# Half of the one-hot batches for spreading gates moved from VectorE to GpSimd

**Profiler page.** How to read it: one execution, slowest core, us unless ns; L and a number is a source line. 1 busy time by engine, 2 the same in 40 slices (tenths; PEclk the granted TensorE clock), 3 DMA queues, 4 the chain that set the end, 5 groups by cost and what they waited for, 6 DMA issues and landing times.

```text
span 534.7 us, 7106 instructions; the slowest of 8 cores (529.0 to 534.7 us)
## 1 busy us (share of the span) xinstructions
PE 400.3 (75%) x2377; PEld 208.1 (39%) x2377; DVE 358.4 (67%) x1093; ACT 181.3 (34%) x538; POOL 191.4 (36%) x178
## 2 busy tenths in 40 slices
PE   3449989988988799253553676858899877869993
PEld 1346556438982333010110232312455444435531
DVE  4752687544878999799999899984233332424485
ACT  1100172103136308052441745543534333433340
POOL 7900000000534336642424345238244453543401
PEclk9999899898897798775858679887799999989997
DMA  7999999999998998999999999939999999999961
GB/s 229 330 327 329 332 304 354 333 335 345 333 303 286 316 327 263 319 340 344 343 339 317 335 332 340 337 140 289 312 340 337 338 341 310 340 329 345 332 240 39
DMA packets 29413, 166.10 MB, mean 311 GB/s; under 512 B 8685, under 2 KB 9197, under 8 KB 10179
## 3 DMA queue, kind: packets, MB, share of 16 engines
q0 software_dynamic: 20976, 120.39, 67.4%
q1 hardware_dynamic: 7056, 45.04, 25.3%
q10 hardware_dynamic: 1344, 0.20, 0.2%
HBM read 195.73 MB, written 0.52 MB: 367 GB/s over the span
## 4 chain that ended last, share of the span: by engine, by line
DVE 35%; PE 32%; DMA 16%; issue 8%; ACT 6%; POOL 1%; POOLq 0%; SPq 0%; DVEq 0%; ACTq 0%
DMA w_out_then_wpq<-in_uv_dram,expert_u 8%; PE ps L796 6%; PE ps L834 6%; DVE w_in_then_mix_then_wpq L1218 5%; PE ps L696 5%; DMA w_ada_pieces<-in_w_ada_dram 4%; DVE z L1183 4%; DVE w_ada_pieces L1218 4%; DMA w_in_then_mix_then_wpq<-in_uv_dram,expert_u 4%; DVE early L1248 3%; DVE w_out_then_wpq L1218 3%; PE ps L754 3%; PE ps L915 3%; PE ps L659 2%; DVE early L1016 2%
## 5 line engine op out<-in xcount | busy, mean ns | idle before, releaser
L834 PE MATMUL ps<-w_out_then_wpq,diag 64*64 64x512 f32 x240 | 62.5, 715 | 22.2 <-ACT diag L452 16.9
L834 PE MATMUL ps<-w_in_then_mix_then_wpq,diag 64*64 64x512 f32 x352 | 59.7, 702 | 19.8 <-ACT diag L452 16.4
L834 PE MATMUL ps<-w_ada_pieces,diag 64*64 64x512 f32 x256 | 55.5, 709 | 24.4 <-ACT diag L452 22.7
L545 ACT ACTIVATE act_u<-hid 128x1 f32<-128x1 f32 x128 | 25.5, 199 | 128.0 <-DVE w_ada_pieces L1218 31.7
L438 POOL DMA_INDIRECT w_ada_pieces<-in_uv_dram,expert_u x34 | 37.3, 1097 | 80.9 <-DVE expert_u L1158 29.9
L438 POOL DMA_INDIRECT w_in_then_mix_then_wpq<-in_uv_dram,expert_u x45 | 51.4, 1142 | 41.4 <-PE ps L915 24.7
L438 POOL DMA_INDIRECT w_out_then_wpq<-in_uv_dram,expert_u x31 | 35.9, 1157 | 44.5 <-PE ps L834 17.9
L1016 DVE SCALAR_TENSOR_TENSOR early<-w_ada_pieces,c_act,early 128x1024 f32<-128x1024 f32 x29 | 37.3, 1286 | 4.3 <-DMA w_ada_pieces<-in_w_ada_dram 3.1
L452 ACT ACTIVATE weight<-act_u,gates 128x1 f32<-128x1 f32 x128 | 37.8, 295 | 4.2
L452 ACT ACTIVATE early<-ps 128x1024 f32<-128x1024 f32 (+1 forms) x28 | 25.2, 902 | 32.3 <-PE ps L652 15.7
L1218 DVE SCALAR_TENSOR_TENSOR w_in_then_mix_then_wpq<-w_in_then_mix_then_wpq,score 128x1024 f32<-128x1024 f32 x20 | 24.1, 1222 | 17.8 <-DMA w_in_then_mix_then_wpq<-in_uv_dram,expert_u 12.7
(11 more groups left out here) (267 smaller groups left out, 812.5 us busy)
## 6 DMA issues: line engine op xcount, KB each, us to landing
w_ada_pieces<-in_w_ada_dram SPq DMA_DIRECT2D x20, 1024.0 KB, 11.2
w_in_then_mix_then_wpq<-in_w_pq_dram SPq DMA_DIRECT2D x5, 1024.0 KB, 12.9
w_out_then_wpq<-in_w_out_dram SPq DMA_DIRECT2D x2, 2048.0 KB, 32.4
w_in_then_mix_then_wpq<-in_w_qkv_dram SPq DMA_DIRECT2D x4, 768.0 KB, 17.8
w_ada_pieces<-in_w_pq_dram SPq DMA_DIRECT2D x3, 1024.0 KB, 19.8
w_out_then_wpq<-in_w_ada_dram SPq DMA_DIRECT2D x3, 1024.0 KB, 23.3
w_in_then_mix_then_wpq<-in_w_pin_dram SPq DMA_DIRECT2D x1, 2048.0 KB, 25.6
early<-in_xT_dram SPq DMA_DIRECT2D x1, 1024.0 KB, 12.9
```

The source lines that it names most:

```text
L545: nc.scalar.activation(act_u[:, k:k + 1], hid[:, k:k + 1], ACT.Gelu).then_inc(gelu_done, 1)
L834: last = mm(bank(4 + 2 * c + half)[home, :], tile_diag[rows_r, (k + c) % 8, :], slot[rows_r, D + half * NB:D + (half + 1) * NB], start=(k ...
```

**Old kernel.**

| what | value |
|---|---|
| time, median of 3 runs | 540.23 us (538.58 to 540.72) |
| the profiled execution | 536.52 us, its slowest core's span 534.7 us |
| spans of the 8 cores | 529.0 to 534.7 us |
| busy over the span | PE 75%, DVE 67%, ACT 34%, POOL 36% |
| chain that ended last | DVE 35%, PE 32%, DMA 16%, issue 8% |
| busy from 305 to 326 us | PE 15.89, DVE 20.51, POOL 10.31 us; DMA share 1.00 |
| busy from 326 to 348 us | PE 16.40, DVE 21.93, POOL 8.28 us; DMA share 0.97 |
| DMA share from 348 to 354, 354 to 360 us | 0.40, 0.27 |

**Computes.**

```python
# x: (1, 1024, 1024) float32; attention, pooling and two layer norms around it are left out
def peer_ffn(h, w_pq, peer_k1, peer_k2, peer_u, peer_v):
    q = (h @ w_pq).reshape(B, S, 8, 2, 128)
    s1 = jnp.einsum('bshc,kc->bshk', q[..., 0, :], peer_k1)
    s2 = jnp.einsum('bshc,kc->bshk', q[..., 1, :], peer_k2)
    v1, i1 = lax.top_k(s1, 16)
    v2, i2 = lax.top_k(s2, 16)
    comb = (v1[..., :, None] + v2[..., None, :]).reshape(B, S, 8, 256)
    vals, flat = lax.top_k(comb, 16)
    e = i1[flat // 16] * 128 + i2[flat % 16]          # take_along_axis
    g = softmax(vals)
    # per token 128 experts e with gates g
    hid = einsum('td,tkd->tk', x, peer_u[e])
    act = gelu(hid) * g
    return einsum('tk,tkd->td', act, peer_v[e])
```

**Patch.** The batches with an odd number are made on GpSimd. VectorE makes a batch with one instruction of 128x512; GpSimd makes it with four of 128x128, one for each token, each with the token's key as a scalar per partition. They stand in its program behind the issue of a gather: batch b behind that of pick `spread_after(b) + 11`, that is batches 1, 3, ..., 31 behind gathers 66, 67, ..., 81. A batch waits, as before, for the spread that frees its row buffer, and the first one for the turned tables too. TensorE waits for odd batches on a semaphore of their own.

```diff
+POOL_AHEAD = 11
...
+            def row_ones(b):
+                if b == 1:
+                    pool.wait_ge(by_pick_taken, 1)
+                if b >= ROW_BUFS:
+                    pool.wait_ge(spread_done, b - ROW_BUFS + 1)
+                for s in range(BATCH):
+                    t = b * BATCH + s
+                    last = nc.gpsimd.tensor_scalar(one_row[:, b % ROW_BUFS, s, :], iota_row[:, :], by_pick[:, 0, t:t + 1], None, ALU.is_equal)
+                last.then_inc(pool_row_ones_ready, 1)
+
             for turn, (what, n) in enumerate(ORDER):
                 if what == PICK:
                     gather_pick(turn, n)
+                    for b in range(1, BATCHES, 2):
+                        if n == spread_after(b) + POOL_AHEAD:
+                            row_ones(b)
                 elif what == HOT_ROWS:
                     gather_hot(turn, n)
...
             def spread(b):
 
                 g = b // PER_TURN
-                pe.wait_ge(row_ones_ready, b + 1)
+                pe.wait_ge(pool_row_ones_ready if b % 2 else row_ones_ready, b // 2 + 1)
...
                     if k == spread_after(b):
                         if b % PER_GROUP == 0:
                             col_ones(b // PER_GROUP)
-                        row_ones(b)
+                        if b % 2 == 0:
+                            row_ones(b)
```

More of the change, by code:

```diff
@@ L302, in build @@
         halves_ready, by_pick_turned, row_ones_ready = sem("halves_ready"), sem("by_pick_turned"), sem("row_ones_ready")
+        pool_row_ones_ready = sem("pool_row_ones_ready")
         spread_done, strips_copied, shares_turned, hot_shared, hot_rows_ready, hot_w_ready = sem("spread_done"), sem("strips_copied"), sem("shares_turned"), sem("hot_shared"), sem("hot_rows_ready"), sem("hot_w_ready")
```

**Outcome.** Run time went up by 7.1%.

The kernel with the change takes 577.74 us (575.75 to 580.68, 10 runs) against 539.86 us (538.19 to 540.87, 10 runs) before: 37.9 us more, a ratio of 1.0705 with a 95% interval from 1.0683 to 1.0728. The profiled execution took 579.88 us, its slowest core's span is 578.1 us.

What follows compares the result with a forecast made beforehand. GpSimd's in-order queue was taken to bound the first hot gather: 304 + 51 + 21 = 376 us, plus some 7 us, near 383 instead of 355.5. That 28 us delay reaches the end: 567 us, range 550 to 592 us.

Steps and rivals of the forecast that it cites:

- this mechanism: GpSimd's 64 in-series instructions, the last four directly ahead of the first hot gather, delay that gather by 28 us.
- DMA starves meanwhile: During the spreading a gather leaves GpSimd only every 4.6 us, where DMA moved one in about 3.1 us; nothing is hidden.
- the 10 us that the prediction took off its chain: VectorE's chain of waits in the spreading loses 16 of 32 one-hot batches, about 16 x 0.61 = 10 us.
- 0.8 us for one GpSimd instruction: Taken between 0.61 us at best and 1.17 us average of similar GpSimd instructions; 16 x 4 x 0.8 = 51 us.
- The 15 gathers: Gathers between GpSimd's batches, about 1.1 us each with 0.27 us of idle time, 21 us together.
- the tail from the last batch to the hot gather: Last spread, strips, their turn and VectorE's 2.3 us reduction, some 7 us after GpSimd's last batch at 376 us.
- The batches began: GpSimd's batches can't start before VectorE has taken the turned tables, at 303.74 + 0.29 = 304.0 us.
- The gather was forecast for 383 us: First hot gather on GpSimd goes out near 383 us instead of 355.5, 28 us later, and the delay reaches the end.
- expected VectorE to leave the memory quieter: At 1.17 us an instruction the delay would be 51 us, less what GpSimd gains from quieter memory; no size given.
- The way to the other side: One-token GpSimd instructions without waits cost about 0.3 us, hot gathers start 4 us earlier, about 536 us; faster by over 0.5%: 0.06.

**Why the prediction was right, and which term was too small.**

The change moves half of the one-hot batches, 16 of 32, from VectorE to 64 one-token instructions on GpSimd, between its gathers. It cost 37.9 us (539.86 to 577.74 us, ratio 1.0705, 1.0683 to 1.0728).

- **The main cause.** GpSimd issues in program order, and the one-hot instructions stand ahead of the first hot gather. A hot gather loads a row that all tokens share, and the gathers behind the first one wait for it. On the slowest core the one-hot instructions take 61.9 us, with 15 gathers of 1.09 us between them, from 307.3 to 388.8 us, and the first hot gather goes out 39.8 us later on average over the cores. With these instructions kept but nobody reading their result, and VectorE making all batches as before, the kernel took 577.44 us: the hot keys were there at about 361 us and the gather still left at 392.4 us. So it is the time on GpSimd's queue, not a wait for late rows. The prediction named this mechanism, and that the loss would reach the end of the kernel; it did, nearly in full (39.8 us at the gather, 37.9 us at the end).
- **DMA starves meanwhile.** This was forecast and holds: the DMA share was 0.97 to 1.00 from 305 to 348 us before, and is 0.61 from 305 to 348 and 0.47 from 348 to 390 us after, since gathers leave every 5.3 us on average (81.5 us, less the last batch of 2.4 us, over 15 gathers).
- **VectorE's batches were on the path, for somewhat less than the 10 us that the prediction took off its chain (16 x 0.61 us).** With the odd batches made by neither engine, and TensorE reading the even rows in their place, the kernel took 528.89 against 539.02 us, a gain of 10.1 us. The first hot gather went out 6.5 us earlier on average, and the wrong rows led to 0.95 MB less of transfers a core, an estimated 2.8 us at 337 GB/s, so about 7 us of the gain are the batches' own. In the change nothing of it is seen, because GpSimd has become the slow engine: against the kernel without the odd batches it loses 48.9 us (577.74 - 528.89, across two sets of runs), or about 46 us with the missing transfers counted.
- **The term that was mis-sized: 0.8 us for one GpSimd instruction.** It measured 0.98 us on the slowest core and 0.96 to 0.99 us on the others, so 61.9 us stood where the prediction had 51. The 15 gathers came to 19.6 us with what lies around them (21 forecast) and the tail from the last batch to the hot gather to 7.1 us (7 forecast). The batches began at 307.3 instead of 304.0 us on this core, and at 304.3 us on average: the prediction began them when VectorE has taken the turned tables, but they also stand behind the issue of the gather of pick 66, which ended at 304.03 + 0.99 = 305.0 us in the kernel before. The gather was forecast for 383 us and left at 395.9 us on the slowest core, and the time of 577.7 us is 10.7 us above the 567 us forecast, inside its range of 550 to 592 us.
- **What stands in place of the 0.8 us.** Two prices: 0.59 us while VectorE is idle, and 1.0 to 1.7 us on average over a batch while it works (batches of four in 2.35 us, or in 4.0 to 6.7 us). The prediction took one value between the 0.61 and 1.17 us of its rows and expected VectorE to leave the memory quieter; 24.1 of the 61.9 us are what VectorE adds to 64 x 0.59 us. With VectorE's products of this stretch cut to 128 of their 1024 columns and GpSimd's work untouched, its mean fell to 0.75 us and the kernel to 564.67 us. The Trainium skill, page "SBUF — State Buffer", section "Who interferes with whom", says that a VectorE instruction with two SBUF inputs contends with a GpSimd instruction that reads SBUF. The trace agrees: VectorE's products and one-hot batches have two such inputs, and GpSimd's instructions take 0.59 us without them and up to 2.39 us beside them (longest of the 64). The same section says that a VectorE instruction with at most one SBUF input, outside certain modes, does not contend. Here too the trace agrees: in the run whose GpSimd rows nobody reads, the 15 instructions wholly inside VectorE's one-input reduction of 2.28 us took 0.59 to 0.64 us.
- **The way to the other side.** The prediction's way to a faster kernel, about 536 us, needed about 0.3 us for a one-token instruction. The shortest of the 64 took 0.59 us. With one instruction of 512 columns for a batch, which compares the first token's key for all four, GpSimd took 1.58 us at best. The two lengths put a column at 2.6 ns and an instruction at 0.26 us before its first column, an estimate; by it, 128 columns alone are 0.33 us. Even so the kernel took 550.05 us, 11.0 us more than before. The Trainium skill, page "GPSIMD Engine Reference", section 3 "Performance versus the Vector engine", has GpSimd 1.96 times as slow as VectorE for an addition of two tensors over 2048 columns. Here the ratio is higher: a batch of 512 columns takes VectorE 0.68 us and GpSimd 1.58 us in one instruction, 2.3 times as long, or 2.35 us in four, 3.5 times as long.

**What to carry to other kernels.**

An engine that is busy for only 36% of the span may still hold the key to the path: GpSimd did nothing in this stretch but issue gathers, but in order, and nearly each microsecond put in front of the gather that DMA waits for came back as a microsecond of the kernel (39.8 us there, 37.9 us at the end). Before moving work to such an engine, add its time between two issues and compare it with the time DMA needs for one transfer: here 1.3 us of issue left about 1.8 us of the 3.1 us that a gather takes (1.05 MB at 337 GB/s), and the batch in four instructions needs 2.35 us at best. The one wide instruction, 1.88 us on average, is already above that, and its kernel lost 11.0 us. Price an instruction on GpSimd by what it takes while VectorE runs, not by the best one in the trace, and test the gain by itself first: leaving the work out altogether showed at most 10 us to be had, which is the budget that any new place for it must stay under. Then compare the bytes moved: a kernel that leaves work out can also fetch less, as 0.95 MB here, and its gain is then too large.

**What the runs showed of the hardware beyond that.**

- The hold falls mostly on GpSimd in this stretch. Beside GpSimd's instructions VectorE's product took 1.21 to 1.39 us (1.21 to 1.27 before) and its one-hot batch 0.71 us (0.69 before), while GpSimd's instruction took 0.98 us on average against 0.59 us alone.
- A wait for GpSimd on one engine spreads over a shared ring of buffers: VectorE, with half of its batches gone, sat idle for 36.7 us ahead of the other half, where it sat idle for 0.5 us ahead of all 32 before.
- TensorE was granted a clock of 0.75 of full speed from 305 to 348 us and 0.72 from 348 to 390 us, where it had 0.84 from 305 to 326 us and 0.92 from 326 to 348 us before. These are means of stretches in which it stood at 2.4 GHz for a part and at 1.2 GHz for the rest. It was busy 21.3 us of the first 43 us after, and 32.3 us before (15.89 + 16.40). Over the whole kernel the same matmuls were busy 414.5 instead of 400.3 us. From the first hot gather to the end of the slowest core the kernel took 182.2 us after and 179.2 us before, so at most 3.0 us of the loss came behind that gather.
